# Three score levels of a recurrence head in one TensorE visit, with the sample outputs cut into column groups

### What is the reference?

```python
def step(S, inp):                 # one chunk of one head; the prompt
    qc, lfc, kc, vc = inp
    b = jnp.cumsum(lfc, axis=1)
    diff = b[:, :, None] - b[:, None]
    decay = jnp.where(causal, jnp.exp(jnp.where(causal, diff, 0.0)), 0.0)
    scores = jnp.einsum('bthd,btshd,bshd->btsh', qc, decay, kc)
    o = (jnp.einsum('btsh,bshe->bthe', scores, vc)
         + jnp.einsum('bthd,bhde->bthe', qc * jnp.exp(b), S))
    S_new = (jnp.exp(b_last)[..., None] * S
             + jnp.einsum('bshd,bshe->bhde', kc * jnp.exp(b_last[:, None] - b), vc))
# a sample token is one step of the same recurrence from its own state: o = S_new^T q
```

### Which lines change?

Levels 0, 1 and 2 of a head become one visit that fills one PSUM bank in three column ranges. Level 0 was 32 matmuls of keys against queries; now VectorE multiplies keys and queries elementwise into `KTQ`, and four matmuls against the constant `ones_rms` sum them, as level 1 did already with its products of neighbours. `hp_a(h, 1)` gains that product and the `extend` of level 1. The visit waits for both. VectorE then copies the three ranges one after another. The steps that stood between the three old visits follow the joint visit in `SLOTS`. The eight sample outputs of a head, each one matmul with 128 weight columns and one moving column, become 32 matmuls in four groups of 32 weight columns; in `SLOTS` the outputs stand ahead of a score level.

```diff
+VISITS = [(0, 1, 2), *((l,) for l in range(3, len(LEVELS) + 1))]
 SLOTS = [
-    ("1 1", "2", "2", "2 load+ 1", "2 s0", "sig+ 2 vb", "2 a+ 1", "2 b+"),
-    ("2 kt", "1 kv 1", "1 o save 1", "1 ms0 1 load+ ms1", "1 s0 ms2 1", "1 vb sig+ f0 1", "1 f1 a+ 1 y", "f2 2 b+"),
-    ("1 kt x gelu0", "1 kv 1 gelu1", "1 o save gl0", "ms0 1 ms1 gelu2 load+ gl1 gelu3", "1 s0 gl2 ms2 q3 gl3", "1 sig+ f0 f1 f2 glu 2", "2 a+ vb 1", "1 b+"),
-    ("1 kt 1", "1 kv 1 mld0", "2 o save", "1 ms0 1 ms1 f0", "1 s0 1 ms2 mld1 f1 f2", "2 z out 2 zh 1 zl mld2 wload", "1 mix0 1 mix1", "1 ml0 vb ml1 mix2 1 ml2"),
+    ("1 1 2 2", "2 load+ 1", "2 s0", "sig+ 2 vb", "2 a+ 1", "2 b+"),
+    ("2 kt 1 kv 1 1 1 o save", "1 ms0 1 load+ ms1", "1 s0 ms2 1", "1 vb sig+ f0 1", "1 f1 a+ 1 y", "f2 2 b+"),
+    ("1 kt x gelu0 1 kv 1 gelu1 1 o save gl0", "ms0 1 ms1 gelu2 load+ gl1 gelu3", "1 s0 gl2 ms2 q3 gl3", "1 sig+ f0 f1 f2 glu 2", "2 a+ vb 1", "1 b+"),
+    ("1 kt 1 1 kv 1 mld0 2 o save", "1 ms0 1 ms1 f0", "1 s0 1 ms2 mld1 f1 f2", "2 z out 2 zh 1 zl mld2 wload", "1 mix0 1 mix1", "1 ml0 vb ml1 mix2 1 ml2"),
 ]
...
     for h in range(HEADS):
-        for l in range(len(LEVELS) + 1):
-            o.append(("level", h, l))
-            for step in SLOTS[h][l].split():
+        for i, ls in enumerate(VISITS):
+            o.append(("level", h, ls[-1]))
+            for step in SLOTS[h][i].split():
                 run(step, h)
...
                 elif kind == "level":
                     l = step[2]
-                    if l == 0:
-                        pe.wait_ge(kf_ready, c + 1)
-                    elif l == 1:
+                    if l == 2:
                         pe.wait_ge(qp_ready, c + 1)
-                    else:
-                        pe.wait_ge(lv_ready, len(LEVELS) * c + l - 1)
+                    pe.wait_ge(lv_ready, len(LEVELS) * c + l - 1)
                     u = Use(step)
...
-                    if l == 0:
-                        for i in range(NC):
-                            for j in range(CH // SB):
-                                t = slice(i * CH + SB * j, i * CH + SB * j + SB)
-                                last = nc.tensor.matmul(u.ps[block_of(j), i * SB:(i + 1) * SB], K[c % 2][:, t], Q[c % 2][:, t],
-                                                        start=True, stop=True)
-                    elif l == 1:
+                    if l == 2:
+                        own = diagonal().rearrange("p (c j x) -> p c j x", j=CH // SB, x=SB)
+                        for j in range(CH // SB):
+                            nc.tensor.matmul(u.ps[block_of(j), scores(0)].rearrange("p (c x) -> p c x", x=SB),
+                                             ones_rms[:, 0:SB], own[:, :, j, :], start=True, stop=True)
                         pairs = neighbours(c).rearrange("p (c j x) -> p c j x", j=CH // SB, x=SB // 2)
...
-                        last = nc.tensor.matmul(u.ps[:, b:b + 1], S0[:, b, :], Q[c % 2][:, TP + b:TP + b + 1], start=True, stop=True)
+                        for j in range(CH // SB):
+                            last = nc.tensor.matmul(u.ps[block_of(j), b:b + 1], S0[:, b, block_of(j)], Q[c % 2][:, TP + b:TP + b + 1],
+                                                    start=True, stop=True)
...
-                me(STT(neighbours(h), k0, float(P), q1, ALU.mult, ALU.mult), qp_ready)
+                me(STT(neighbours(h), k0, float(P), q1, ALU.mult, ALU.mult))
+                if h == 0:
+                    dve.wait_ge(ys_out, 16 * HEADS)
+                    dve.wait_ge(s5_out, 16 * HEADS)
+                me(STT(diagonal(), K[h % 2][:, 0:TP], float(P), Q[h % 2][:, 0:TP], ALU.mult, ALU.mult), qp_ready)
+                me.sync()
+                extend(h, LEVELS[0])
...
+                ls = next(v for v in VISITS if v[-1] == l)
                 hh = LEVELS[l - 1]
+                if l == 2:
+                    double(h, 1)
+                if l > 2:
+                    extend(h, hh)
+                if h and l == 2:
+                    dve.wait_ge(dg_used, h)
+                for i in ls:
+                    if i == 1:
+                        extend(h, hh)
+                    if i != ls[0]:
+                        me.sync()
+                    x = ps[:, scores(i)].rearrange("p (c n) -> p c n", c=NC)
+                    if i == 0:
+                        me(dve.copy_predicated(DG[:, :, :], masks[:, 0:1, :].to_broadcast([P, NC, SB]), x))
+                        continue
...
```

More of the change, by code:

```diff
@@ L581, in layer @@
         fq_in, (sg_in, s0_in, hp_saved, hs_saved) = two("fq_in"), sems("sg_in s0_in hp_saved hs_saved")
-        sig_done, sg_done, kf_ready, qp_ready, lv_ready = sems("sig_done sg_done kf_ready qp_ready lv_ready")
+        sig_done, sg_done, qp_ready, lv_ready = sems("sig_done sg_done qp_ready lv_ready")
         sf_ready, sq_ready, rms_e, o_full, o_out = sems("sf_ready sq_ready rms_e o_full o_out")
@@ L648, in neighbours, with diagonal, scores @@
             return DP[h % 2][:, 0:TP // 2]
+        def diagonal():
+            return KTQ[:, 0:TP]
+        def scores(l):
+            at = {1: 2 * NC * SB // 2, 2: 3 * NC * SB // 2}.get(l, 0)
+            return slice(at, at + (NC * SB if l == 0 else NC * SB // 2))
         def block_of(j):
@@ L1803, in _ @@
                     l = step[2]
-                    if l == 0:
-                        pe.wait_ge(kf_ready, c + 1)
-                    elif l == 1:
+                    if l == 2:
                         pe.wait_ge(qp_ready, c + 1)
-                    else:
-                        pe.wait_ge(lv_ready, len(LEVELS) * c + l - 1)
+                    pe.wait_ge(lv_ready, len(LEVELS) * c + l - 1)
                     u = Use(step)
                     q2 = lambda a: a.rearrange("p (b two x) -> p b two x", two=2, x=LEVELS[l - 1])[:, :, 1, :]
-                    if l == 0:
-                        for i in range(NC):
-                            for j in range(CH // SB):
-                                t = slice(i * CH + SB * j, i * CH + SB * j + SB)
-                                last = nc.tensor.matmul(u.ps[block_of(j), i * SB:(i + 1) * SB], K[c % 2][:, t], Q[c % 2][:, t],
-                                                        start=True, stop=True)
-                    elif l == 1:
+                    if l == 2:
[3 more added lines that the diff above has]
+                                             ones_rms[:, 0:SB], own[:, :, j, :], start=True, stop=True)
                         pairs = neighbours(c).rearrange("p (c j x) -> p c j x", j=CH // SB, x=SB // 2)
                         for j in range(CH // SB):
-                            last = nc.tensor.matmul(u.ps[block_of(j), 0:NC * SB // 2].rearrange("p (c x) -> p c x", x=SB // 2),
-                                                    ones_rms[:, 0:SB], pairs[:, :, j, :], start=True, stop=True)
-                    elif l < ACT_LEVEL:
+                            nc.tensor.matmul(u.ps[block_of(j), scores(1)].rearrange("p (c x) -> p c x", x=SB // 2),
+                                             ones_rms[:, 0:SB], pairs[:, :, j, :], start=True, stop=True)
+                    if l < ACT_LEVEL:
+                        part = u.ps[:, scores(l)]
                         for i in range(NC):
@@ L1826, in _ @@
                                 t = i * CH + SB * j
-                                last = nc.tensor.matmul(u.ps[SB * j:SB * j + keys(l), i * SB // 2:(i + 1) * SB // 2].rearrange("p (b x) -> p b x", x=LEVELS[l - 1]),
+                                last = nc.tensor.matmul(part[SB * j:SB * j + keys(l), i * SB // 2:(i + 1) * SB // 2].rearrange("p (b x) -> p b x", x=LEVELS[l - 1]),
                                                         K[c % 2][:, t:t + keys(l)], q2(QP[c % 2][:, t:t + SB]), start=True, stop=True)
@@ L2378, in hp_a @@
                     dve.wait_ge(sig_done, h + 1)
-                    me(TS(K[h % 2][:, :], K[h % 2][:, :], oml[:, h:h + 1], None, ALU.mult), kf_ready)
+                    me(TS(K[h % 2][:, :], K[h % 2][:, :], oml[:, h:h + 1], None, ALU.mult))
                     me(TS(f[:, :], f[:, :], oml[:, h:h + 1], lb[:, h:h + 1], ALU.mult, ALU.add))
@@ L2409, in level @@
                 ps, fr = use(("level", h, l))
[L2410 to L2416, removed]
-                hh = LEVELS[l - 1]
[L2418 to L2421, removed]
+                ls = next(v for v in VISITS if v[-1] == l)
+                hh = LEVELS[l - 1]
+                if l == 2:
[13 more added lines that the diff above has]
+                        continue
+                    w = LEVELS[i - 1]
+                    half2 = lambda a: a.rearrange("p c (b two x) -> p c b two x", two=2, x=w)[:, :, :, 1, :]
+                    me(dve.copy_predicated(half2(DG[:, :, :]), half2(masks[:, i:i + 1, :]).to_broadcast([P, NC, SB // (2 * w), w]),
+                                           x.rearrange("p c (b x) -> p c b x", x=w)), fr if i == l else None)
                 me.sync()
```

### What does the profiler show before the change?

How to read it: one execution, slowest core, us unless ns; L and a number is a source line. 1 busy time by engine, 2 the same in 40 slices (tenths; PEclk the granted TensorE clock), 3 DMA queues, 4 the chain that set the end, 5 groups by cost and what they waited for, 6 DMA issues and landing times.

```text
span 1198.5 us, 24092 instructions
## 1 busy us (share of the span) xinstructions
PE 1169.3 (98%) x9718; PEld 1129.2 (94%) x9718; DVE 815.0 (68%) x1498; ACT 508.3 (42%) x850; POOL 180.3 (15%) x152
## 2 busy tenths in 40 slices
PE   8999999999899999999999999999999999999996
PEld 8998889998798999999999999999999999999995
DVE  6995777557887557798627863686458844786547
ACT  5411212436755446665314541355125521554335
POOL 5210000100000244200210021001200030001365
PEclk9999999999899999999999999999999999999998
DMA  8441223527444411411372127222731255122503
GB/s 298 117 123 50 83 84 122 179 61 222 118 124 165 178 36 40 139 37 46 91 256 90 55 64 273 103 60 55 240 133 55 56 180 193 54 56 61 206 25 119
DMA packets 84815, 139.31 MB, mean 116 GB/s; under 512 B 26360, under 2 KB 52504, under 8 KB 84696
## 3 DMA queue, kind: packets, MB, share of 16 engines
q1 hardware_dynamic: 84704, 137.77, 35.8%
HBM read 97.89 MB, written 40.03 MB: 115 GB/s over the span
## 4 chain that ended last, share of the span: by engine, by line
PE 86%; DVE 7%; ACT 2%; issue 2%; DMA 2%; SPq 1%; POOL 0%; POOLq 0%; ACTq 0%; DVEq 0%
PE psum L1984 31%; PE psum L1668 16%; PE psum L1956 15%; PE psum L1687 6%; PE psum L2067 5%; PE psum L1745 3%; PE psum L1657 1%; DVE R L2594 1%; PE psum L1798 1%; PE psum L1780 1%; DMA raw<-in_w_up 1%; PE psum L1793 1%; DMA raw<-in_w_units 1%; PE psum L1865 1%; PE psum L1827 1%
## 5 line engine op out<-in xcount | busy, mean ns | idle before, releaser
L1984 PE MATMUL psum<-XH,wh 128*128 128x258 f32 x640 | 181.4, 283 | 3.0 <-DVE TR L2599 1.5
L1984 PE MATMUL psum<-XH,wl 128*128 128x258 f32 x640 | 181.0, 283 | 0.0
L1984 PE MATMUL psum<-TR,wh 128*128 128x258 f32 x640 | 180.9, 283 | 0.0
L1984 PE MATMUL psum<-XL,wh 128*128 128x258 f32 x640 | 179.8, 282 | 0.0
L1598 POOL TENSOR_TENSOR wl<-raw,wh 128x512 fp32r<-128x512 f32 (+2 forms) x36 | 57.7, 1606 | 567.7 <-ACT wh L1273 557.1
L1984 PEld LDWEIGHTS psum<-XH,wh 128*128 128x128 f32 x640 | 121.0, 189 | 3.7 <-issue 3.7
L1956 PE MATMUL psum<-AH,wl 128*128 128x344 f32 x384 | 123.1, 320 | 0.0
L1956 PE MATMUL psum<-AL,wh 128*128 128x344 f32 x384 | 123.1, 320 | 0.0
L1956 PE MATMUL psum<-AH,wh 128*128 128x344 f32 x384 | 122.8, 320 | 0.0
L1984 PEld LDWEIGHTS psum<-XL,wh 128*128 128x128 f32 x640 | 121.5, 190 | 0.0
L1984 PEld LDWEIGHTS psum<-XH,wl 128*128 128x128 f32 x640 | 120.9, 189 | 0.0
(11 more groups left out here) (413 smaller groups left out, 2807.3 us busy)
## 6 DMA issues: line engine op xcount, KB each, us to landing
raw<-in_w_up SPq DMA_DIRECT2D x44, 512.0 KB, 4.1
ub<-rscr SPq DMA_DIRECT2D x16, 516.0 KB, 5.0
rscr<-ub SPq DMA_DIRECT2D x16, 516.0 KB, 3.2
raw<-in_w_dn SPq DMA_DIRECT2D x32, 256.0 KB, 3.4
raw<-in_w_units SPq DMA_DIRECT2D x15, 512.0 KB, 4.8
fscr<-st SPq DMA_DIRECT2D x10, 516.0 KB, 3.0
R<-in_xT SPq DMA_DIRECT2D x8, 516.0 KB, 6.5
RS<-rscr SPq DMA_DIRECT2D x8, 516.0 KB, 4.4
```

Of the source, the lines that this page charges most:

```text
L1984: ins = nc.tensor.matmul(psum[:, bank, 0:QW], a[:, k * P:(k + 1) * P], x, start=(start and p_ == 0), stop=(stop and p_ == 2), skip_group_c ...
```

### How long did it take before?

| | |
|---|---|
| Time, median of 3 runs | 1200.25 us (1199.51 to 1201.22) |
| Profiled execution, its span | 1198.5 us |
| TensorE matmul busy | 1169.3 us, 98% of the span |
| TensorE weight load busy | 1129.2 us, 94% |
| VectorE busy | 815.0 us, 68% |
| ScalarE busy | 508.3 us, 42% |
| TensorE's share of the chain that ended last | 86% |
| Stretch of the four heads, 215 to 395 us | TensorE busy 169.85 of 180 us, VectorE 129.47 |

### What happened to the run time?

Slower: a run takes 1.5% more time than it did.

The changed kernel takes 1218.83 us (median; 1217.03 to 1220.45) against 1199.88 us before (now the median of four runs; the table above had three). The ratio is 1.0153, with a 95% interval from 1.0141 to 1.0165: 19 us slower. The profiled execution took 1219.35 us and its span is 1217.6 us.

The account below looks back on a forecast made before the run. TensorE was taken to bound the head stretch (busy 169.85 of 180 us). Waits of 19 us against 8 us saved gave about 11 us slower, plus some 5 us of half clock, less a little: 1214 us, between 1206 and 1221.

Parts of the forecast that it names:

- Its reason: Head stretch: TensorE takes steps in fixed order, so idling at the joint visit until VectorE has prepared it is lost time.
- The waits: TensorE ahead of the joint visits of heads 0 to 3: 4.4, 3.8, 5.7 and 5.3 us of idling, together 19 us.
- The sum for head 0: Head 0: TensorE arrives at 217.3 us; neighbour products, diagonal product (about 1.2) and extend (1.23) delay the start to 221.7 us.
- the forecast's fixed lag: Heads 1 to 3: neighbour products on VectorE start 0.6, 2.5 and 2.1 us after TensorE's arrival.
- The savings: TensorE work and waiting removed in the heads: 3 us, 4 us and 1 us, together 8 us.
- 3 for the joint visit: Levels 0 and 1 (0.9 and 0.55 us) become eight wide matmuls (0.65 us): about 0.8 us a head, 3 us in all.
- 4 for the sample outputs: Sample outputs: 1.77 us becomes about 0.7 as 64 small records in column groups; about 1.1 us a head, 4 in all.
- 1 at the transposes: Heads 2 and 3: the second half of the transposes no longer waits for the level-0 copy, worth 1 us.
- The half clock: TensorE after idling: a 3.4 us stretch had cost about 2.4 us; two new waits doing that would add some 5 us.
- The way to the other side: VectorE finishes the joint preparation before TensorE arrives, so only savings count: about 1192 us; chance of faster 0.06.

### Why was the prediction right, and where its sizes were off?

The prediction said slower, 1214 us within 1206 to 1221, and 1218.83 us was measured. Its reason holds, and it is the main cause. Level 0 needs only the scaled keys, so TensorE could start it while VectorE was still preparing the head. The joint visit also needs the neighbour products, the diagonal product and the first `extend`, and nothing stands ahead of it to cover them. In the changed kernel TensorE idles 21.7 us at the four joint visits, and its idle time over the heads grows by 21.4 us. Two runs isolate this. Making level 0 wait for the neighbour products, with no work added, cost the kernel before 10.9 us for 10.1 us of waits; the joint visit waits for the diagonal product and the `extend` as well, some 2.4 us more a head. Putting level 0 back in its old place and form, with the sample outputs and the joining of levels 1 and 2 kept, gave 1198.76 us. The diagonal product left with level 0 there; what it costs by itself, beyond its 1.2 us in the chain ahead of the visit, was not measured.

The waits: 4.4, 3.8, 5.7 and 5.3 us were forecast, summing to 19; 4.34, 3.71, 4.75 and 8.91 us were measured. The sum for head 0 (neighbour products, a diagonal product of 1.2 us, an `extend` of 1.23 us) came out within 0.1 us. Head 3 was mis-sized by 3.6 us. The forecast took from the trace before that VectorE starts the neighbour products of head 3 2.1 us after TensorE arrives; in the changed kernel it was 5.7 us (they started at 348.66, and TensorE had been idle since 351.85 - 8.91 = 342.94). The view by stretches, from the neighbour products of head 2 to those of head 3, in the kernel before and then in the changed one (VectorE is the third busy time):

```profile
292.32:333.44 41.12, 34.93 (x552) 31.62 (x551) 34.07 (x58) 30.59 (x48) 0.00 (x0) 0.92 0.42 122
```

```profile
302.91:348.66 45.75, 32.71 (x545) 29.36 (x545) 35.50 (x58) 30.63 (x48) 0.00 (x0) 0.95 0.35 103
```

VectorE took 4.6 us longer: 1.4 us more work, and 10.2 us of idling in place of 7.1, of which 2.5 us went to the joint visit itself, which could not start before VectorE was done (the wait for level 1 had been 1.2), and 2.8 us to the matmuls of the state updates (0.2 before). TensorE took the same 41.6 us from its arrival at head 2 to its arrival at head 3 as before (41.5): the new wait of 4.75 us stands in place of 3.4 us in which the kernel before had idled in the middle of level 5, with half clock after it. So VectorE fell behind TensorE, which the forecast's fixed lag left out. This follows from the two traces; no run isolates it.

The savings: 8 us were forecast: 3 for the joint visit, 4 for the sample outputs, 1 at the transposes. When the waits were filled with matmuls on constants, the joint visit took 1.32 us at full clock from its start to the next part, about 1.5 us with the switches from a part and back; the three old visits took about 2.3 us counted with switches (0.9, 0.55 and about 0.85). So some 0.8 us a head is right. The sample outputs alone were worth 1.8 us (0.8 to 3.1 by the interval) and not 4, although the block itself shrank from 1.77 to about 0.75 us a head: the traces suggest that part of what TensorE gains in the heads turns into waiting for VectorE. With the sample outputs changed alone, the transposes in head 3 waited 1.87 us for the copy of level 0, against 0.40 us before. At the transposes the changed kernel still waited 0.7 us, against 1.2 before, so 0.5 us was saved and not 1. The waits, 2.7 us longer than forecast, and the savings, some 2.6 us smaller by these figures, make up about the 4.8 us between 1214 and 1218.83. The Trainium skill, page "TensorE: Matmul & The Clock Gate", section "Part 3: Packing small matmuls — row/col tiling", says that matmuls whose outputs lie in different strips of 32 partitions run concurrently. The trace is in line with it: with the sample outputs changed alone, 64 small records take 0.65 us where 16 records of full width took 1.77 us.

The half clock: 5 us were forecast, from two of the four waits at 2.4 us each. It followed all four: the granted clock was 0.50 after the wait in head 0, 0.60, 0.54 and 0.50 in a stretch of two microseconds after each of the others, and the mean over the heads fell from 0.98 to 0.94. Filling all four waits with matmuls won back about 4 us, some 1 us a wait. So the count was too low and the price too high, and that the sum came near is luck. The half clock is a real but smaller part of the loss. The Trainium skill, same page, section "Part 1: The HAM clock gate (the "warmup" mystery)", states two levels, 1.2 and 2.4 GHz. The trace agrees, with 0.50 and 1.00 as the settled granted values and 0.92 us against 0.58 us for the same three matmuls of 344 columns behind the joint visit of head 0.

The way to the other side, that VectorE would be done before TensorE arrives, did not happen in any head: each `extend` ended only 0.1 us before TensorE's start, after 3.7 us of idling or more.

Moving two or three projection parts of 1.42 us in front of each joint visit, with every instruction kept, brought back only 8.3 us (1210.49 us). In heads 0 and 1 the waits at the visit vanished, but the transposes behind it then waited 2.4 to 2.8 us in heads 1 to 3 for VectorE to copy the shared bank out, which took it 3.2 us, 1.2 of them an `extend` between the copies. Whether a head has enough parts to cover both gaps was not tried.

### What carries over to other kernels?

Before visits to an engine are joined, look at what the earliest of them needs: the joint visit starts when the latest of its inputs is ready, and the head start of the first is lost. On an engine that is 96% busy in a fixed order, count that wait first, since 0.8 us saved a visit did not pay for 4 to 9 us. A shared bank also stays taken until its last copy, with whatever the copying engine does in between, so cover has to stand behind a joint visit as well as in front of it. And a lag between two engines read from the old trace does not hold once one of them waits for the other: here it grew from 2.1 to 5.7 us.

### What did the runs show of the hardware beyond that?

TensorE also stopped in the middle of a level's matmuls, with no engine that the profile names. This happened in level 5 of head 2 in the kernel before, for 3.39 us up to 316.54 us, and in the changed kernel one head earlier:

```profile
285.99 0.46 PE L1833 MATMUL psum<-QK 128*16 128x16 f32 x36
288.61 0.37 PE L1833 MATMUL psum<-QK 128*16 128x16 f32 x28 [2.16 <-issue]
```

The view of the changed kernel by stretches, at that time and after it:

```profile
286.00:288.00 2.00, 0.45 (x37) 0.35 (x37) 0.00 (x0) 1.68 (x2) 0.00 (x0) 1.00 0.98 379
...
290.00:292.00 2.00, 2.00 (x8) 2.00 (x8) 1.93 (x8) 1.36 (x2) 0.00 (x0) 0.50 1.19 198
```

The DMA share (the last but one number of a line) is 0.98 at 379 GB/s while TensorE stands still, and in the kernel before it was 1.06 between 312 and 314 us, where its stop began. A high share alone does not bring a stop: between 258 and 260 us of the changed kernel it was 1.05 at 357 GB/s with TensorE busy throughout. Both stops were followed by half clock: 0.50 in the second line, and 0.50 from 316 to 322 us in the kernel before. The stops differ between kernels in place and length: with level 0 put back the longest was 0.54 us, with the wait alone 3.26 us. So a difference of 2 or 3 us between two single traces can be theirs. Their cause was not tested.
